# Input awaited by TensorE alone, first casts moved between turned copies, layer 1 query products 128 columns wide

## What was changed

Three places. (1) The SyncE queue no longer waits for x in the constants' stage; TensorE waits for it before its first transpose. The load of slab 0 is issued ahead of the taps, and ScalarE casts slab 0 between its fourth and fifth copy of turned tokens. (2) In `peer_front`, ScalarE likewise casts block 0 between its fourth and fifth copy, and issues the load of the keys after the eighth copy instead of ahead of the first. (3) In `own_peer`, the query products move all 128 columns of the turned tokens (the 64 own tokens twice) instead of 64, and ScalarE copies the 128 columns plainly instead of repeating 64.

```diff
@@ -87,17 +87,15 @@
         return self.nc.Block()
 
 
-def make_constants(nc, c, h, x):
+def make_constants(nc, c, h, x, x_loaded):
 
     with Stage(nc, "const") as s:
         zeroed, made, itoa, copied = s.sem("zeroed"), s.sem("made"), s.sem("iota"), s.sem("copied")
-        load = s.sem("load")
         iota_i = s.sb("iota_i", [P, P], I32)
         with s.block() as block:
             @block.sync
             def _(sp):
-                sp.dma_start(h[:], x).then_inc(load, 16)
-                sp.wait_ge(load, 16)
+                sp.dma_start(h[:], x).then_inc(x_loaded, 16)
 
             @block.gpsimd
             def _(pool):
@@ -237,7 +235,7 @@
 CONV = 4
 
 
-def gdn_project(nc, c, name, x, xTh, xTl, w_in, conv_w, qkvT, z, logits):
+def gdn_project(nc, c, name, x, x_loaded, xTh, xTl, w_in, conv_w, qkvT, z, logits):
 
 
     ROUND_SLABS = 4
@@ -263,11 +261,12 @@
         with s.block() as block:
             @block.sync
             def _(sp):
+                slabs.load(sp, 0, 0)
                 sp.dma_start(taps[0:CONV * GDN_QKV, :], conv_w.rearrange("j (t c) -> (j t) c", c=P)).then_inc(load_taps, 16)
                 with nc.allow_non_contiguous_dma(reason="sixteen columns"):
                     sp.dma_start(tail[:], w_in[:, (QKV_SLABS + Z_SLABS) * SLAB:].rearrange("(k p) n -> p k n", p=P)).then_inc(load_taps, 16)
                 for i in range(0, ROUNDS):
-                    for n in range(ROUND_SLABS):
+                    for n in range(0 if i else 1, ROUND_SLABS):
                         slabs.load(sp, i * ROUND_SLABS, n)
                 for n in range(Z_SLABS):
                     slabs.load(sp, QKV_SLABS, n)
@@ -288,6 +287,7 @@
             @block.tensor
             def _(pe):
                 pe.sem_inc(projected, 2 * SLAB_TILES)
+                pe.wait_ge(x_loaded, 16)
                 turn.on_pe(pe)
                 pe.wait_ge(load_taps, 32)
                 n = CONV * GDN_QKV
@@ -351,8 +351,11 @@
 
             @block.scalar
             def _(act):
-                turn.on_act(act)
+                for k in range(KC // 2):
+                    turn.act_step(act, k)
                 slabs.split_high(act, 0, 0, 0)
+                for k in range(KC // 2, KC):
+                    turn.act_step(act, k)
                 act.wait_ge(taps_ready, 1)
                 nc.scalar.copy(conv[1][:, 0:1], tapsT[:, 0:1]).then_inc(silued, 2)
 
@@ -1077,7 +1080,7 @@
                 norm.on_pool(pool)
 
 
-def gdn_layer(nc, c, h, w_in, conv_w, a_log, dt_bias, norm_g, w_out, ln_g, ln_b):
+def gdn_layer(nc, c, h, x_loaded, w_in, conv_w, a_log, dt_bias, norm_g, w_out, ln_g, ln_b):
 
     with Stage(nc, "gdn") as s:
         o, z = s.sb("o", [P, TT, D]), s.sb("z", [P, TT, D])
@@ -1088,7 +1091,7 @@
             logits = s1.sb("logits", [P, TT, 2 * GDN_HEADS])
             with Stage(nc, "gdn_x") as s2:
                 xTh, xTl = s2.sb("xTh", [P, KC, SEQ], F32R), s2.sb("xTl", [P, KC, SEQ], F32R)
-                gdn_project(nc, c, "gdnp", h, xTh, xTl, w_in, conv_w, qkvT, z, logits)
+                gdn_project(nc, c, "gdnp", h, x_loaded, xTh, xTl, w_in, conv_w, qkvT, z, logits)
             gdn_normalize_gates(nc, c, "gdnn", qkvT, logits, a_log, dt_bias, gate)
             gdn_recur(nc, c, "gdnr", qkvT, gate, z, norm_g, o, square_sums)
         project_out(nc, c, "gdnq", o, square_sums, w_out, h, ln_g, ln_b)
@@ -1587,7 +1590,7 @@
         ids, gate = s.sb("ids", [P, N], U32), s.sb("gate", [P, N])
         fold = s.sb("fold", [P, P])
         turned = [s.ps(f"turned{i}", [P, 4, P]) for i in range(2)]
-        qps = [s.ps(f"qps{i}", [P, OWN]) for i in range(2)]
+        qps = [s.ps(f"qps{i}", [P, P]) for i in range(2)]
         sps = [s.ps(f"sps{i}", [P, 1, NKEYS]) for i in range(SCORES)]
         both = [t[:].rearrange("p j t -> p (j t)") for t in turned]
 
@@ -1642,7 +1645,7 @@
                         pe.wait_ge(qready, n - 1)
                     at = slice(n % SLAB_TILES * P, (n % SLAB_TILES + 1) * P)
                     for k in range(KC):
-                        last = nc.tensor.matmul(qps[n % 2][:], w[n // SLAB_TILES % LOADS][:, k, at], hT[:, k, 0:OWN],
+                        last = nc.tensor.matmul(qps[n % 2][:], w[n // SLAB_TILES % LOADS][:, k, at], hT[:, k, :],
                                                 start=(k == 0), stop=(k == KC - 1))
                     last.then_inc(projected, 1)
 
@@ -1672,8 +1675,7 @@
 
                     if n >= 2:
                         act.wait_ge(scored, n - 1)
-                    nc.scalar.copy(qT[n % 2][:].rearrange("p (a t) -> p a t", a=2),
-                                   qps[n % 2][:].unsqueeze(1).broadcast_to([P, 2, OWN])).then_inc(qready, 1)
+                    nc.scalar.copy(qT[n % 2][:], qps[n % 2][:]).then_inc(qready, 1)
 
                     for part in range(PARTS - 1):
                         if n == 2 * heads[part].stop + EXP_DELAY:
@@ -2301,9 +2303,12 @@
 
             @block.scalar
             def _(act):
+                for k in range(KC // 2):
+                    turn.act_step(act, k)
+                blocks.split_high(act, 0)
+                for k in range(KC // 2, KC):
+                    turn.act_step(act, k)
                 act.dma_start(keysT, keysT_in).then_inc(load_k, 16)
-                turn.on_act(act)
-                blocks.split_high(act, 0)
                 blocks.split_high(act, 1)
                 for n in range(SETS):
                     blocks.split_high(act, n + 2)
@@ -2558,8 +2563,9 @@
     with Stage(nc, "trunk") as s:
         c = {n: s.sb(n, [P, P]) for n in ("ident", "ones", "upper", "lower", "strict", "block16", "iota")}
         h = s.sb("h", [P, TT, D])
-        make_constants(nc, c, h, tokens(x))
-        gdn_layer(nc, c, h, a_w_in[0], a_conv_w[0], a_a_log, a_dt_bias, a_norm_g, a_w_out[0],
+        x_loaded = s.sem("x_loaded")
+        make_constants(nc, c, h, tokens(x), x_loaded)
+        gdn_layer(nc, c, h, x_loaded, a_w_in[0], a_conv_w[0], a_a_log, a_dt_bias, a_norm_g, a_w_out[0],
                   ln_g[0, 0:1], ln_b[0, 0:1])
         peer_layer(nc, c, "p0", h, peer_w_q[0], keysT[0], u, uT, v, vp, gates, early)
         with Stage(nc, "layer1") as s1:
```

## What the kernel has to compute

```python
# layer 0: gated DeltaNet mix, then PEER; layer 1: MLA attention, then PEER
def gated_deltanet(h, w_in, ...):
    proj = h @ w_in                       # (512, 1024) @ (1024, 4112), first product of the program
    ...
def peer(h, w_q, sub_keys, u_tab, v_tab): # once in each layer
    def block(xb):
        q = (xb @ w_q).reshape(tb, PEER_HEADS, 2, PEER_DHALF)      # w_q is (1024, 2048)
        sc = jnp.einsum('thpd,hpnd->thpn', q, sub_keys, ...)
        top_s, top_i = lax.top_k(sc, PEER_TOPK)
        ...                               # 16 best of the 256 sums for each head
        hid = jnp.einsum('td,ted->te', xb, u_tab[ids], ...)        # 128 gathered rows for each token
        act = (gate * jax.nn.gelu(hid, approximate=False)).astype(xb.dtype)
        return jnp.einsum('te,ted->td', act, v_tab[ids])
```

## The kernel as it stood

| what | value |
|---|---|
| three runs | 2359.68, 2321.78 and 2535.9 us, median 2359.68 |
| profiled execution, its own time | 2322.86 us |
| its span (slowest core; all cores) | 2320.2 us (2294.4 to 2320.2) |
| busy, PE / DVE / ACT / POOL | 89% / 66% / 35% / 25% |
| first product of `gdn_project` | 29.30 us |
| first product of `peer_front` | after 7.0 us of waiting for GpSimd's low rest of block 0, at 580.1 us |
| `own_peer`, one query product (16 passes of a 128x64 matmul) | 3.53 us of weight loads, 3.51 us of matmuls |
| `own_peer`, first gather of part 1 / of part 2 / gather 13 | 2080.24 / 2100.86 / 2137.88 us |
| 51 gathers from 2137.9 to 2298 us | 334 GB/s, DMA share 0.96 |
| attention, 1980 to 2040 us, with plain f32 matmuls of 128 and 512 columns | granted clock 1.00, DMA share 0.00 to 0.16 |

### Its profile

One profiled execution on the slowest core, in us unless ns is written; L12 is line 12 of the kernel. 1 busy time (PEld: TensorE's weight loads), 2 busy tenths in 40 slices (PEclk: granted clock), 3 DMA queues, 4 the chain that ended last, 5 costly groups with the idle time before them and its releaser, 6 DMA issues. The chain is left out here.

```text
span 2320.2 us, 29740 instructions; the slowest of 8 cores (2294.4 to 2320.2 us)
## 1 busy us (share of the span) xinstructions
PE 2058.4 (89%) x10883; PEld 1756.8 (76%) x10883; DVE 1534.0 (66%) x3328; ACT 809.1 (35%) x1489; POOL 580.3 (25%) x412
## 2 busy tenths in 40 slices
PE   6999799976998999999999989989999976986775
PEld 5877499966888998999899867778877864575332
DVE  3550765634689986787688567777788874446854
ACT  2223244332223564465366333333333323310000
POOL 2432100022320231132033323323333401011440
PEclk8999999978999999999999989999999988965898
DMA  4220000021325899989988989999999947047996
GB/s 127 93 91 19 2 1 1 1 91 46 99 78 183 238 288 287 269 288 294 302 270 289 315 279 328 328 313 332 331 339 325 334 132 274 3 135 278 340 341 231
DMA packets 200063, 482.31 MB, mean 208 GB/s; under 512 B 16080, under 2 KB 113840, under 8 KB 183280
## 3 DMA queue, kind: packets, MB, share of 16 engines
q1 hardware_dynamic: 101840, 235.56, 31.6%
q0 software_dynamic: 46224, 201.87, 26.7%
q10 hardware_dynamic: 51856, 43.00, 5.8%
HBM read 436.07 MB, written 44.30 MB: 207 GB/s over the span
## 5 line engine op out<-in xcount | busy, mean ns | idle before, releaser
L2043 PE MATMUL p0f_block_ps<-p0f_hTh,p0f_block_h 128*128 128x384 f32 (+1 forms) x1152 | 405.1, 352 | 34.4 <-ACT p0f_gel L2328 14.1
L2043 PE MATMUL p0f_block_ps<-p0f_hTh,p0f_block_l 128*128 128x384 f32 (+1 forms) x1152 | 395.9, 344 | 0.0
L2043 PE MATMUL p0f_block_ps<-p0f_hTl,p0f_block_h 128*128 128x384 f32 (+1 forms) x1152 | 395.8, 344 | 0.0
L2063 POOL DMA_INDIRECT p0h_tail<-in_u_dram,p0h_ids x128 | 153.8, 1201 | 505.3 <-DVE p0h_tail L2070 429.8
L2480 PE MATMUL p0e_ops<-p0e_vh,p0e_acth 128*128 128x512 f32 x768 | 239.5, 393 | 26.1 <-DVE p0e_actl L2509 26.1
L2043 PEld LDWEIGHTS p0f_block_ps<-p0f_hTh,p0f_block_h 128*128 128x128 f32 x1152 | 219.5, 191 | 46.1 <-issue 25.5
L2480 PE MATMUL p0e_ops<-p0e_vl,p0e_acth 128*128 128x512 f32 x768 | 238.0, 391 | 0.0
L2480 PE MATMUL p0e_ops<-p0e_vh,p0e_actl 128*128 128x512 f32 x768 | 237.8, 391 | 0.0
L2021 ACT CAST p0f_block_h<-p0h_tail 128x1024 fp32r<-128x1024 f32 x144 | 151.2, 1050 | 213.0 <-PE p0f_block_ps L2043 190.3
L2043 PEld LDWEIGHTS p0f_block_ps<-p0f_hTl,p0f_block_h 128*128 128x128 f32 x1152 | 219.7, 191 | 4.6
L2043 PEld LDWEIGHTS p0f_block_ps<-p0f_hTh,p0f_block_l 128*128 128x128 f32 x1152 | 218.9, 190 | 5.2
(11 more groups left out here) (498 smaller groups left out, 3819.1 us busy)
## 6 DMA issues: line engine op xcount, KB each, us to landing
p0h_tail<-in_uT_dram SPq DMA_DIRECT2D x128, 512.0 KB
p0h_tail<-in_vp_dram SPq DMA_DIRECT2D x42, 1024.0 KB
early<-p0f_gel ACTq DMA_DIRECT2D x128, 192.0 KB
p0h_spare<-in_vp_dram SPq DMA_DIRECT2D x22, 1024.0 KB
gdnp_raw<-in_a_w_in_dram SPq DMA_DIRECT2D x16, 1024.0 KB, 5.6
gates<-p0h_yard ACTq DMA_DIRECT2D x32, 512.0 KB, 7.8
p0e_ge<-early SPq DMA_DIRECT2D x42, 384.0 KB
p0h_spare<-gates SPq DMA_DIRECT2D x43, 256.0 KB
```

The lines of the kernel that those rows point to most:

```text
L2043: last = self.nc.tensor.matmul(self.bank[r % 2][:, 0:cols], w[:, k, :], x[:, k, 0:cols], start=(k == 0 and m == 0), stop=(k == KC - 1 and ...
L2063: self.nc.gpsimd.indirect_dma_start(self.rows[i % self.RING], None, self.u_tab, bass.IndirectOffsetOnAxis(ap=self.ids[:, i:i + 1], axis=0) ...
```

## Timing with the edit

Run time went down by 0.65%.

The time after is 2311.23 us (median of 20 runs) against 2329.62 us before (median of 20). The ratio is 0.9935 with a 95% interval of 0.9916 to 0.9954: a small but clear gain, about 15 us of 2323 (11 to 20 by the interval). The profiled execution took 2308.24 us, its span is 2306.3 us (cores from 2283.2 to 2306.3 us; before 2294.4 to 2320.2). In some executions the cores of one die show a lower granted clock and take longer; they are left out of all ratios, and where a profile holds such a die, only the cores of the other one are read.

A forecast was written before the change was run, and what follows sets the result against it. The prediction saw three places on the path, with layer 1's stage bound by the gathers' bandwidth once its waits vanish. It summed 2322.9 - 5.5 + 2 - 20 = 2299 us, range 2278 to 2332.

The forecast's parts named there:

- Step 1: Opening: slab 0, issued earlier, arrives at 17 us and TensorE starts near 24 instead of 29.3 us: 5.5 us less.
- Step 2: Layer 0's front: block 0's cast comes 3 us earlier, but the keys go out near 576 us; costs about 2 us.
- Step 3: Layer 1: with 128 columns the clock rises after a few us; a product falls from 3.5 towards 1.8 us.
- Step 4: Layer 1: slab and gather 13 waits vanish; earlier start (about 9 us) plus idle DMA (9 to 11), about 20 us.
- The rival: Layer 1: clock stays at 0.50, wider passes cost 0.1 us more, 256 times; about 2345 us, no own chance given.

## Review

### Why the prediction was right in kind and too large

**Main cause of the gain.** In layer 1's PEER stage TensorE's query products moved 64 columns, at granted clock 0.50 (1.2 GHz), for more than 80 us; with 128 columns the clock rises to 1.00 (2.4 GHz) 3 to 6 us into the stage, and the 16 passes of a product take 1.95 us instead of 3.51. Scores, chosen rows and slab loads come earlier by it, so the gathers of expert rows, whose transfers bind the stage, start 18.2 us instead of 26.3 us into it. The stage from the first query product to the end falls from 265.7 to 253.2 us in the mean of the cores: 12.5 us of the 15 us that the time fell. With this part alone the stage took 253.7 us and the time's ratio was 0.9956 (0.9911 to 1.0). Three executions with 128 columns have the stage at 253.0 to 253.7 us; with 64 columns it took 265.7 us, 268.0 us and, on a slower chip, 270.6 us, so its gain may be up to 2 us larger than 12.5.

**Step 1, the opening: slab 0 arrives at 17 us, TensorE starts near 24, 5.5 us less.** Right in mechanism, slightly small: slab 0 was there 14.6 to 15.6 us into the span, not at 17, and the first product moved from 28.4 to 21.9 us, 6.5 us. That all of it is passed on to the end is not shown. With the opening alone the ratio was 0.9986 (0.996 to 1.0012), which holds both 6.5 us and nothing; the mean span of the cores, in all runs of that kernel, fell by 4.5 us, give or take 3 (an estimate from two sets of runs).

**Step 2, layer 0's front: the cast comes 3 us earlier, the keys later, plus 2 us.** Both happened. In the mean of the cores the cast stood 5.7 us after the first transpose instead of 8.8 us, and TensorE waited for the keys (8.80 us on the slowest core) instead of for GpSimd's rest. The two nearly cancel: 12.5 us became 13.0 us, so the cost is 0.5 us or nothing, and not 2. Two sizes were off and made up for each other in part. The keys were supposed to go out about 9 us after the first transpose (576 us against 566.8); they went out 6.0 us after it, because the issue did not wait for the last four copies. Their megabyte took 6.9 us, not 5 to 6. The first product before, put at 580.1 us, stands at 579.5 us in the trace. With the keys' load put back to the front the 13.0 us became 14.0 us, since block 0 then arrives later and holds four copies behind its cast on ScalarE.

**Step 3, the clock in layer 1: it rises after a few us, and a product falls from 3.5 towards 1.8 us.** Right for the rise, and it was the step with most at stake: 64-column passes, each as long as its weight load (0.22 us), had kept TensorE busy in all of 19 us at clock 0.50, and with twice the columns the clock rose to 1.00 and a product took 1.95 us. The Trainium skill, "TensorE: Matmul & The Clock Gate", section "What's actually happening", says that the throttled state is the default and that activity releases it. The trace agrees in part: each stage began at 0.50 after a pause and the clock rose once 128-column products ran, but before the change weight loads and matmuls filled 19.00 of 19.00 us and the clock stayed at 0.50. What the step left out is that the clock falls again when TensorE has waited: it was 0.50 for two or three stretches of 3 to 21 us on every core, and its mean over the products was 0.74 to 0.79, so that 10 or 11 of a core's 16 products took about 2 us and the others 2.4 to 4.7.

**Step 4, what the faster products are worth: 20 us. This is the step that failed; it measured 12.5.** It was made of 9 us for the earlier start of the gathers and of 9 to 11 us for the half-idle DMA at the end of the products, on the ground that the wait for a slab and GpSimd's wait at gather 13 would vanish and all idle DMA time would be gained. Three things were wrong in it.
- *The waits did not vanish.* The last of the eight slabs is issued after the product of set 9, and the scores between the products wait for VectorE's rankings, in all 9.9 us instead of 1.6. So this slab went out 6 to 12 us after the first gather (on the slowest core 7.8 us, behind seven gathers, and it landed 35.5 us after its issue). The kernel before had two waits for slabs, of which the forecast counted one: together they took 19.2 us in the mean of the cores, and the one wait that is left takes 16.1 us. GpSimd's wait for the last product, ahead of gather 13 of 64, went from 31.9 to 25.1 us only.
- *So not all idle DMA time was regained.* Summed over 4 us windows up to the last gather's landing, the DMA engines idle 27.3 us of the stage before and 10.9 us after, in the mean of the cores (within 1 us, by where the last window is cut): 16.4 us less, 8.1 of them in the stage's first 60 us and 8.2 between 60 and 100 us, where 9 and 9 to 11 were forecast.
- *A filled gap is taken in part from the neighbour core.* While a core's DMA is idle, its neighbour's runs faster. In the kernel before (windows of cores 0 to 3, each core's time from its own start):
```profile
core 0: us, PE busy (x) PEld busy (x) DVE busy (x) ACT busy (x) POOL busy (x), PEclk, DMA share, GB/s
...
2120.00:2130.00 10.00, 10.00 (x19) 4.22 (x18) 8.64 (x19) 0.61 (x3) 5.36 (x5) 0.77 0.99 401
2130.00:2140.00 10.00, 10.00 (x24) 4.37 (x23) 8.35 (x20) 1.77 (x4) 8.17 (x7) 1.00 1.01 428
...
core 1: us, PE busy (x) PEld busy (x) DVE busy (x) ACT busy (x) POOL busy (x), PEclk, DMA share, GB/s
...
2120.00:2130.00 10.00, 5.40 (x26) 5.40 (x26) 9.03 (x31) 0.27 (x1) 0.00 (x0) 0.50 0.29 110
2130.00:2140.00 10.00, 8.90 (x24) 5.45 (x25) 6.25 (x16) 2.25 (x6) 5.11 (x5) 0.64 0.53 175
...
core 2: us, PE busy (x) PEld busy (x) DVE busy (x) ACT busy (x) POOL busy (x), PEclk, DMA share, GB/s
...
2130.00:2140.00 10.00, 10.00 (x21) 4.24 (x20) 8.05 (x17) 0.61 (x3) 5.93 (x5) 0.86 1.00 409
...
core 3: us, PE busy (x) PEld busy (x) DVE busy (x) ACT busy (x) POOL busy (x), PEclk, DMA share, GB/s
...
2130.00:2140.00 10.00, 8.81 (x39) 8.39 (x39) 6.06 (x16) 2.11 (x5) 1.85 (x2) 0.50 0.02 2
```
Core 0 moves 401 and 428 GB/s while core 1 moves 110 and 175, and core 2 moves 409 while core 3 moves 2. It holds for all four pairs (0 and 1, 2 and 3, 4 and 5, 6 and 7). In windows of 2 us of this stage, a core whose DMA share is over 0.93 moves 407 GB/s in the mean while its neighbour's share is under 0.3 (78 windows), and 339 GB/s while it is over 0.9 (637 windows). With cores of other pairs the two figures are 365 to 384 and 343 to 347. The Trainium skill, "HBM Reference", section "Specifications (TRN2)", says that two cores share a memory domain, with about 358 GB/s for each when both stream and about 425 for one alone; the rows agree, with 339 and 407 as measured here. After the change windows with an idle neighbour are rarer: they make up 8.5 us of a core's stage instead of 19.5, and the mean rate of a core while its DMA is busy falls from 346.6 to 342.6 GB/s. An estimate from these rows: for 11 us less a core runs 68 GB/s faster; that is 0.75 MB, or 2.2 us at 342.6 GB/s.

The time to the last gather's landing splits so: before, 74.0 MB at 346.6 GB/s is 213.5 us, and with 27.3 us idle 240.8 us; after, 74.2 MB at 342.6 GB/s is 216.6 us, and with 10.9 us idle 227.5 us. It is 13.3 us shorter: 16.4 us are regained as idle time and 3.1 us are paid back, 2.5 of them in the lower rate. The rates come from the same windows as the idle time, so this is how the time divides and not a second proof of it. The work behind the last gather takes about 1 us more, which leaves the 12.5 us.

**Is it the slab wait that holds the rest?** No. With the last three slabs not loaded, TensorE's products ended almost 18 us earlier (49.1 instead of 66.9 us into the stage, on cores 4 to 7), and the stage shortened by 5.8 us only, although 3 MB less were moved: what came after the products grew from 185.7 to 197.8 us. This shows that the stage is bound by the bytes and by what the DMA engines idle. That the sharing between two cores costs 2 to 3 us is an account from the two traces and was not tried by itself.

**The sum.** The stages give 6.5 - 0.5 + 12.5 = 18.5 us, the time 15 (11 to 20). The rest, 3.5 us, is within the interval and within the scatter of layer 0's long stage (1309.7, 1313.2, 1313.3 and 1315.5 us in four executions on kernels that are alike in it, the kernel before having the shortest), so it can't be assigned.

**The rival**, a clock that stays at 0.50 and wider passes at 0.1 us more each, did not come: the clock rose to 1.00, and where it was low after a wait, a product of 128 columns took 3.6 us, 0.1 us for all 16 passes more than one of 64 columns (3.5). Its price was added up slightly wrong: 2322.9 + 25.6 + 5 - 5.5 is 2348 us and not 2345.

### What to carry to other kernels

A busy TensorE is not yet a fast one. Here passes of 64 columns, as short as their own weight loads, kept it busy in 19.00 of 19.00 us at clock 0.50, and passes of 128 columns, half of them repeated, brought 1.00: look at the granted clock of matmuls with few columns, and try wider ones. When a stage is bound by transfers, price a change by the idle DMA time that it removes, and ask for each gap who used the bandwidth meanwhile: a gap of one core was partly its neighbour's gain. Count every wait of a stage, not the longest: here a second one of 4.9 us stood behind the first. And ask in what order loads are issued: the same megabyte took 7.3 us ahead of the gathers and 35.5 us behind seven of them, however fast the engine that asked for it had become.

### What the runs showed of the hardware

- The clock is lost and earned again inside the stage. In the changed kernel (windows of core 6, columns as above, and its TensorE timeline):
```profile
2050.80:2056.80 6.00, 5.85 (x37) 5.66 (x38) 0.48 (x3) 0.53 (x2) 0.00 (x0) 0.76 0.98 273
2056.80:2062.80 6.00, 6.00 (x56) 6.00 (x55) 4.94 (x26) 0.80 (x3) 0.00 (x0) 1.00 0.94 251
...
2086.80:2092.80 6.00, 4.00 (x19) 4.03 (x20) 5.27 (x27) 0.00 (x0) 4.68 (x5) 0.50 0.99 316
```
```profile
2088.80 0.76 PE L1657 MATMUL ownp_sps<-layer_keysT,ownp_qT 128*128 128x128 f32 x2 [8.58 <-DVEq L1709]
2089.36 3.62 PE L1648 MATMUL ownp_qps<-ownp_hT,layer_slab 128*128 128x128 f32 x16
...
2093.20 2.65 PE L1648 MATMUL ownp_qps<-ownp_hT,layer_slab 128*128 128x128 f32 x16
...
2111.77 3.65 PE L1648 MATMUL ownp_qps<-ownp_hT,ownp_w 128*128 128x128 f32 x16 [15.70 <-DMA ownp_w<-in_peer_w_q_dram]
...
2115.48 1.95 PE L1648 MATMUL ownp_qps<-ownp_hT,ownp_w 128*128 128x128 f32 x16
```
  After an 8.58 us wait for VectorE's ranking, and after the 15.70 us wait for the slab, a product takes 3.62 and 3.65 us again, and the one behind it 2.65 and 1.95 us. Waits for the rankings were short before, 2.3 us at most: TensorE has become fast enough to wait for VectorE.
- A core whose neighbour idled reached 401 to 428 GB/s over 10 us in gathers of 8 KB rows (407 in the mean of 2 us windows); two together had mostly 320 to 350 GB/s each (339 in the mean).
- The load on ScalarE's queue did not wait for the copies ahead of it: the keys were issued at 565.16 us, 0.02 us after the cast ahead of them began (565.14 us) and before the four copies between them (566.10 us).
- A plain f32 pass of 128 columns at clock 1.00 comes every 0.12 us (1.95 us for 16), one of 64 columns at clock 0.50 every 0.22 us (3.51 us for 16): twice the columns in 56% of the time.
